# A hybrid mixer layer on eight cores: older keys weighed unmasked against a difference of values, copies moved to ScalarE, new orders of work

## The chip, the cores and the metric

One Trainium2 chip, all 8 cores, one program launched on each. A time is the device time of the slowest core in microseconds (us). TensorE (PE) multiplies matrices and writes to PSUM; VectorE (DVE), ScalarE (ACT) and GpSimd (POOL) do the elementwise work; SyncE (SP) issues nearly all transfers (DMAs). The engines run their own instruction streams in order and wait for each other through semaphores.

## The reference

One layer over x of 2048 tokens by 1024, in float32. The projection `h = x @ w_in` is split into a pooling mixer's input and gate, and queries, keys, values and gate of an attention mixer.

```python
def sliding_window_gqa(q, k, v, sinks, rel_bias):
    ...
    valid = (dist[None] >= 0) & (dist[None] < WINDOW) & (key_abs >= 0)
    ...
    scores = jnp.where(valid[None, :, None, None], scores + bias[None, None], NEG_INF)
    ...
    probs = jax.nn.softmax(jnp.concatenate([scores, sink], axis=-1), axis=-1)[..., :-1]
    out = jnp.einsum('bnhgqk,bnkhd->bnqhgd', probs.astype(v.dtype), vb)

def hybrid_layer(x, ln_g, ln_b, w_in, pool_w, pool_scale, sinks, w_out, rel_bias):
    h = x @ w_in
    u_pool, g_pool, q, k, v, g_attn = jnp.split(h, IN_SPLITS, axis=-1)
    y_pool = multiscale_pool(u_pool, pool_w, pool_scale) * jax.nn.silu(g_pool)
    y_attn = sliding_window_gqa(q, k, v, sinks, rel_bias) * jax.nn.silu(g_attn)
    y = jnp.concatenate([y_pool, y_attn], axis=-1) @ w_out
    return layer_norm(DEEPNORM_ALPHA * x + y, ln_g, ln_b)
```

WINDOW is 128: a query attends to itself and the 127 keys before it. There are 8 query heads of 64 over 2 key/value heads. The pooling mixer takes trailing means over 2, 4, 8 and 16 tokens, one width for each group of 128 channels, less the token, and a 128x128 linear map for each group.

## The kernel before

Each core does 256 tokens (2 blocks `b` of 128) and reads 128 tokens of halo, so 384 columns (`XT`). Every float32 factor is split in two: the high part is the value rounded to the matmul's format (a ScalarE copy to `float32r`), the low part is value minus high part (a subtract on VectorE or GpSimd), and a product is three matmuls: high by high, high by low and low by high.

**Tiles.** `w_in` is taken in 18 tiles of 128 columns: k, q0, q1, v (the head, computed while the input arrives), then u3, a0, a1, q2, q3, u2, u1, u0, a2, a3, p3, p2, p1, p0 (u: pooling input, p: pooling gate, a: attention gate, q: queries). A tile is 24 matmuls, in two halves `tile.X.0` and `tile.X.1` of 12. Its weights are `weights.i` (the DMA; a slot is free when the split of the tile six before is done), then `split.i`: the high part on ScalarE, the low part on VectorE or GpSimd by whose list holds `split.i`. The first half waits for that low part (`low_sem`) and for its PSUM bank, which the tile four before has used and another engine must have read (`wait_out_of`). `take.X` reads a finished tile out of PSUM: ScalarE copies the high part or the tanh, VectorE makes the low part or the gate. Eight slots of `w_out`, weights 18 to 25, follow.

**Attention.** There are four units `n`: (block, key/value head) = (0,0), (1,0), (0,1), (1,1). Queries go in runs of 64, each over a span of 192 keys. In score columns, the first 64 keys (old) and the last 64 (new) share places: for each query and place just one of the two is in the window. `scores.n.t` is 4 matmuls, `bias` adds the bias, `merge` takes the maximum of old and new, `max`, `exp`, `total`, `norm` make the softmax, `transpose` brings the 128 key places to the partitions (rows 0 to 63: the middle keys, rows 64 to 127: old or new), `high` and `low` split it into `pt_hi` and `pt_lo`. GpSimd's `band_high` and `band_low` zero the old ones in `band_hi` and `band_lo`. VectorE's `rest_high` and `rest_low` multiply rows 64 to 127 by a mask (part of `table`) that leaves only the old ones, and put both into `rest`. `weigh` is 6 matmuls: `band_hi` and `band_lo` against the values of middle and new keys (`v2`), `rest` against `v_rest`, the old values, doubled to both halves of the rows by `double`. `values` makes `v2`: it transposes the v tile (3 matmuls) and splits it. `copy`, `sum` and `gate` end a unit on ScalarE and VectorE, `mix` splits it for the output.

**Pooling.** `window.g` on GpSimd is g+1 adds and a short product; it waits for `pooled_ready` of the group before. `pooled.g` on VectorE makes the group's difference and waits for that window; ScalarE and GpSimd split it; `linear.g` multiplies; `gated.g` on VectorE, ScalarE, GpSimd gives the output's factor. `mix_p` and `mix_a` are one buffer each: the next `gated` or `gate` on VectorE waits until GpSimd has made the low part of the last.

**Output.** `out_part` goes over five parts: block 0, block 1 (left half of the columns), then the right half. A part is four slices in the order of `PAIRS` (1, 2, 3, 0). Slice 1 needs gated.3 and gated.2, slice 2 the attention of head 0, slice 3 that of head 1 (for block 0: `mix.2`), slice 0 `gated.0`.

**What sets the order.** Five written lists, one for each engine (`SYNC_ORDER` to `GPSIMD_ORDER`), are run in order after the head. A step that waits holds all that stands behind it on its engine. `low(n)` and `rest_of` wait on the use of their buffers; `band_lo`, `band_hi` and `rest` are single, so the masks of unit n wait for `weigh` of unit n-1 (`av_ready`).

Of the kernel before, what the change touches and what calls it, by code (L numbers as in the profile page):

```python
# [92 lines left out]
""")
TENSOR_ORDER = jobs("""
    tile.u3.0 tile.u3.1 tile.a0.0 values scores.0.0 scores.0.1 tile.a0.1 scores.1.0 tile.a1.0
    tile.a1.1 scores.1.1 tile.q2.0 tile.q2.1 transpose.0 tile.q3.0 tile.q3.1 tile.u2.0 tile.u2.1
    scores.2.0 tile.u1.0 scores.2.1 tile.u1.1 weigh.0 tile.u0.0 scores.3.0 tile.a2.0 tile.u0.1
    transpose.1 tile.a2.1 tile.a3.0 scores.3.1 tile.a3.1 tile.p3.0 tile.p3.1 transpose.2 weigh.1
    linear.3 tile.p2.0 tile.p2.1 tile.p1.0 transpose.3 linear.2 weigh.2 tile.p1.1 linear.1
    tile.p0.0 linear.0 tile.p0.1 weigh.3  # L100
""")
SCALAR_ORDER = jobs("""
    split.4 split.5 take.k take.v split.6 take.q0 take.q1 take.u3 values split.7 exp.0 split.8
    take.a0 norm.0 split.9 split.10 take.q2 split.11 high.0 take.a1 split.12 take.q3 exp.1
    take.u2 double maps split.13 take.u1 split.14 split.15 split.16 norm.1 pooled.3 pooled.2
    high.1 take.u0 copy.0 take.a2 exp.2 pooled.1 norm.2 take.a3 split.17 mix.0 take.p3 high.2
    exp.3 gated.3 copy.1 norm.3 split.18 take.p2 pooled.0 high.3 copy.2 mix.1 split.19 gated.2
    take.p1 split.20 take.p0 gated.1 split.21 mix.2 gated.0 copy.3 split.22 tail split.23 mix.3
    split.24 split.25
""")  # L110
VECTOR_ORDER = jobs("""
    split.4 take.k take.q0 take.q1 constants bias.0.0 bias.0.1 merge.0 max.0 values total.0
    bias.1.0 pooled.3 take.a0 bias.1.1 merge.1 split.9 split.10 max.1 take.q2 low.0 rest_high.0
    take.a1 take.q3 bias.2.0 rest_low.0 bias.2.1 merge.2 split.13 total.1 split.14 pooled.2 maps
    split.16 max.2 rest_high.1 pooled.1 sum.0 low.1 total.2 bias.3.0 bias.3.1 gate.0 take.a2
    merge.3 take.a3 rest_low.1 max.3 take.p3 split.17 gated.3 low.2 total.3 rest_high.2 sum.1
    rest_low.2 gate.1 pooled.0 split.18 take.p2 rest_high.3 low.3 gated.2 rest_low.3 sum.2
    take.p1 gated.1 gate.2 split.19 take.p0 split.20 gated.0 split.21 sum.3 split.22 gate.3
    split.23 split.24 tail split.25
""")  # L120
GPSIMD_ORDER = jobs("""
    split.5 split.6 window.3 split.7 split.8 split.11 split.12 band_low.0 band_high.0 window.2
    window.1 pooled.3 band_high.1 split.15 pooled.2 band_low.1 mix.0 pooled.1 band_high.2
    window.0 band_low.2 pooled.0 gated.3 mix.1 band_high.3 gated.2 band_low.3 gated.1 mix.2
    gated.0 mix.3
# [1120 lines left out]
```

## Time and profile before

| what | value |
|---|---|
| runs of the kernel | 106.94 and 107.32 us, median 107.13 |
| the profiled execution | 107.27 us; its span on the slowest core 105.5 us |
| spans of the eight cores | 104.2 to 105.5 us |
| granted clock of TensorE, mean by core | 0.981 to 0.993 of full speed |
| busy: PE, PEld, DVE, ACT, POOL | 94.2, 87.0, 80.7, 66.3, 53.6 us |
| transfers | 19.30 MB, mean 183 GB/s |

The span is from the core's first instruction to its last; 1.8 us of the execution lie around it. PEld is TensorE's weight load, which overlaps its matmuls. A matmul's busy time is pipelined with the next one's, so the distance from start to start tells its cost, not the mean duration.

### The profile page before, as it was taken

The numbers are of one execution on the slowest core, as the hardware profiler recorded it, in microseconds if no ns is written. First come the engines' busy times: TensorE is split into PE (matmuls) and PEld (weight loads), VectorE is DVE, ScalarE is ACT, GpSimd is POOL, SyncE is SP. The second block draws the span as 40 slices with busy tenths as digits, with TensorE's granted clock in tenths as the row PEclk, the third lists the DMA queues.
The fourth block names the chain that finished last, engine by engine and source line by source line (L and its number), as shares of the span: only waits on it lengthen the run. The fifth ranks groups of instructions, "written<-read, shape, count | busy, mean of one in ns | idle before, by whom it ended". The sixth has DMA issues, their size and how long they took to land. (4 is left out here: it accounts for less than half of the span.)

```text
span 105.5 us, 1857 instructions; the slowest of 8 cores (104.2 to 105.5 us)
## 1 busy us (share of the span) xinstructions
PE 94.2 (89%) x656; PEld 87.0 (82%) x656; DVE 80.7 (77%) x138; ACT 66.3 (63%) x146; POOL 53.6 (51%) x53
## 2 busy tenths in 40 slices
PE   4999779997999999999999999999879999999500
PEld 3687589996899999999989999999756878899400
DVE  1435364848699799998899999999999579359780
ACT  4327275969965999998999969996729360000020
POOL 1000300017999636999799999299584400005060
PEclk9999999999999999999999999999999999999996
DMA  1989999916899966798205998960019840000324
GB/s 43 233 194 299 290 298 332 313 63 88 139 320 320 342 245 196 155 273 292 84 0 141 264 278 294 364 256 3 0 16 278 317 185 0 6 0 0 144 90 163
DMA packets 7092, 19.30 MB, mean 183 GB/s; under 512 B 771, under 2 KB 2860, under 8 KB 6956
## 3 DMA queue, kind: packets, MB, share of 16 engines
q1 hardware_dynamic: 6940, 19.06, 60.3%
q10 hardware_dynamic: 144, 0.13, 0.4%
q8 instruction: 5, 0.08, 0.3%
q14 instruction: 3, 0.02, 0.1%
HBM read 18.13 MB, written 1.06 MB: 182 GB/s over the span
## 5 line engine op out<-in xcount | busy, mean ns | idle before, releaser
L473 PE MATMUL acc<-x_hi,w_hi 128*128 128x256 f32 (+5 forms) x136 | 37.4, 292 | 1.9 <-ACT w_hi L659 1.2
L473 PE MATMUL acc<-x_hi,w_lo 128*128 128x256 f32 (+5 forms) x136 | 36.4, 286 | 0.0
L473 PE MATMUL acc<-x_lo,w_hi 128*128 128x256 f32 (+5 forms) x136 | 36.3, 286 | 0.0
L473 PEld LDWEIGHTS acc<-x_hi,w_hi 128*128 128x128 f32 x136 | 25.4, 190 | 3.6 <-ACT w_hi L659 2.2
L473 PEld LDWEIGHTS acc<-x_lo,w_hi 128*128 128x128 f32 x136 | 25.6, 190 | 0.0
L473 PEld LDWEIGHTS acc<-x_hi,w_lo 128*128 128x128 f32 x136 | 25.6, 190 | 0.0
L1102 POOL TENSOR_TENSOR w_lo<-w_stage,w_hi 128x1024 fp32r<-128x1024 f32 x5 | 12.4, 2496 | 15.2 <-ACT w_hi L659 15.2
L659 ACT ACTIVATE w_hi<-w_stage 128x1024 fp32r<-128x1024 f32 x16 | 16.7, 1052 | 3.5 <-DMA w_stage<-weights 3.5
L848 DVE TENSOR_TENSOR w_lo<-w_stage,w_hi 128x1024 fp32r<-128x1024 f32 x11 | 14.0, 1277 | 3.0 <-ACT w_hi L659 2.9
L659 ACT ACTIVATE w_hi<-head_stage 128x1024 fp32r<-128x1024 f32 (+3 forms) x16 | 11.4, 723 | 1.7 <-DMA head_stage<-head 1.3
L594 PE MATMUL acc<-w_hi,mix_hi 128*128 128x512 f32 (+1 forms) x32 | 11.9, 370 | 0.7 <-POOL mix_lo L1161 0.6
L596 PE MATMUL acc<-w_hi,mix_lo 128*128 128x512 f32 (+1 forms) x32 | 11.7, 366 | 0.0
L595 PE MATMUL acc<-w_lo,mix_hi 128*128 128x512 f32 (+1 forms) x32 | 11.7, 365 | 0.0
L814 ACT ACTIVATE head_stage<-t_ps,rstd 128x192 f32<-128x192 f32 x2 | 0.7, 418 | 14.9 <-POOL rstd L1167 14.9
L1167 POOL TENSOR_TENSOR rstd<-var_eps,minus_half 128x1 f32<-128x1 f32 x2 | 2.4, 1195 | 14.7 <-DVE var_eps L1026 14.7
L659 ACT ACTIVATE x_hi<-head_stage 128x384 fp32r<-128x384 f32 x8 | 4.2, 526 | 7.4 <-DMA head_stage<-head 7.3
L594 PEld LDWEIGHTS acc<-w_hi,mix_hi 128*128 128x128 f32 x32 | 6.0, 188 | 2.5 <-DVE w_lo L848 1.0
L840 DVE TENSOR_TENSOR x_lo<-head_stage,x_hi 128x384 fp32r<-128x384 f32 x7 | 3.9, 558 | 4.8 <-ACT x_hi L659 4.6
L750 ACT ACTIVATE probs<-scores,neg_max 128x129 f32<-128x129 f32 x16 | 6.2, 392 | 1.1 <-DVE neg_max L916 1.1
L596 PEld LDWEIGHTS acc<-w_hi,mix_lo 128*128 128x128 f32 x32 | 6.0, 188 | 1.1
L595 PEld LDWEIGHTS acc<-w_lo,mix_hi 128*128 128x128 f32 x32 | 6.0, 188 | 1.0
L843 DVE TENSOR_TENSOR w_lo<-head_stage,w_hi 128x512 fp32r<-128x512 f32 x7 | 4.8, 693 | 1.9 <-ACT w_hi L659 1.8
(124 smaller groups left out, 206.0 us busy)
## 6 DMA issues: line engine op xcount, KB each, us to landing
w_stage<-weights SPq DMA_DIRECT2D x16, 512.0 KB, 8.5
head_stage<-weights SPq DMA_DIRECT2D x6, 512.0 KB, 8.9
head_stage<-head SPq DMA_DIRECT2D x4, 448.0 KB, 10.1
head_stage<-x_rows SPq DMA_DIRECT2D x1, 1024.0 KB, 11.8
head_stage<-head SPq DMA_DIRECT2D x4, 192.0 KB, 5.5
head_stage<-head SPq DMA_DIRECT2D x2, 256.0 KB, 5.4
head_stage<-head SPq DMA_DIRECT2D x4, 128.0 KB, 5.7
head_stage<-ln_g SPq DMA_DIRECT2D x1, 512.0 KB, 8.0
```

The costliest lines, as they stand in the source:

```text
L473: return mm(to, w[:, i % RING, k * P:(k + 1) * P], x[:, k, first:], start=start, stop=stop)
L594: mm(to, mix_hi[:, k, rows], w_hi[:, i % RING, cols], start=first, stop=False)
L595: mm(to, mix_hi[:, k, rows], w_lo[:, i % RING, cols], start=False, stop=False)
L596: last = mm(to, mix_lo[:, k, rows], w_hi[:, i % RING, cols], start=False, stop=final)
L659: copy = lambda o, i: nc.scalar.activation(o, i, ACT.Copy)
L750: last = nc.scalar.activation(probs[:, h, :], scores[:, g, h, SUB:], ACT.Exp, bias=neg_max[:, h:h + 1], accum_out=exp_sum[:, h:h + 1])
L814: nc.scalar.activation(resid[:, 1, cols], centred_part(0)[:, cols], ACT.Copy, scale=rstd[:, 1:2]).then_inc(scaled, 1)
L840: tt_(out=x_lo[:, k, :], in0=head_stage[:, k, 0:XT], in1=x_hi[:, k, :].bitcast(F32), op=ALU.subtract).then_inc(x_low, 1)
L843: tt_(out=w_lo[:, 0:HT, cols], in0=head_stage[:, k, XT:].rearrange("p (i c) -> p i c", i=HT), in1=w_hi[:, 0:HT, cols].bitcast(F32), op=ALU ...
L848: tt_(out=w_lo[:, i % RING, :], in0=staged(i), in1=w_hi[:, i % RING, :].bitcast(F32), op=ALU.subtract).then_inc(w_split_dve, 1)
L1102: tt_(out=w_lo[:, i % RING, :], in0=staged(i), in1=w_hi[:, i % RING, :].bitcast(F32), op=ALU.subtract).then_inc(w_split_pool, 1)
L1167: tt_(out=rstd[:, b:b + 1], in0=var_eps[:, b:b + 1], in1=minus_half[:, :], op=ALU.pow).then_inc(rstd_ready, 1)
```

## The change

It changes how the old keys are weighed. The probabilities of rows 64 to 127, old and new together, now meet the old values unmasked, and the masked new ones meet the new values less the old ones, so that the sum is the same: for a new key, p(v_new - v_old) + p v_old. For this VectorE makes `v_diff` (step `differ`), v shifted by 128 tokens less v, read from the v tile in PSUM and its copy in SBUF; `values` transposes it too, two matmuls more into `v_ps`, and splits four pieces where it split three. The mask leaves the table, and `rest_high`, `rest_low` and `rest` are gone. `pt_lo` becomes two buffers. Its rows 64 to 127 hold the low residue that `weigh` needs; its rows 0 to 63 are read by `band_low` and then overwritten by ScalarE (step `fill`) with the high rows 64 to 127 of `pt_hi`. `double` is two copies for three. `low(n)` now waits only for the `weigh` of unit n-2. `high(n)` waits for `fill(n-1)`.

All five orders are new. In SyncE's, the table goes ahead of weights.6, weights.7 ahead of the bias, and later weights change places. VectorE and GpSimd share the splits as before: GpSimd's are 5, 6, 7, 8, 11, 12 and 15.

```diff
 TENSOR_ORDER = jobs("""
-    tile.u3.0 tile.u3.1 tile.a0.0 values scores.0.0 scores.0.1 tile.a0.1 scores.1.0 tile.a1.0
+    tile.u3.0 values tile.u3.1 tile.a0.0 tile.a0.1 scores.0.0 tile.a1.0 scores.0.1 scores.1.0
...
-    linear.3 tile.p2.0 tile.p2.1 tile.p1.0 transpose.3 linear.2 weigh.2 tile.p1.1 linear.1
-    tile.p0.0 linear.0 tile.p0.1 weigh.3
+    tile.p2.0 linear.3 weigh.1 tile.p2.1 tile.p1.0 tile.p1.1 linear.2 transpose.3 linear.1
+    weigh.2 tile.p0.0 tile.p0.1 linear.0 weigh.3
...
+        v_diff = sb("v_diff", [P, T])
...
-        pt_lo = sb("pt_lo", [P, GQ, P], F32R)
+        pt_lo = [sb("pt_lo_a", [P, GQ, P], F32R), sb("pt_lo_b", [P, GQ, P], F32R)]
...
-        rest = sb("rest", [P, GQ, P], F32R)
...
-            return [(slice(0, P), slice(0, VB, 2), blocks),
+            steps = v_ps[:, 0:BLOCKS, :].rearrange("p b (g d) -> p b g d", g=KV)
+            return [(slice(0, SUB), slice(0, VB, 2), blocks[0:SUB]),
                     (slice(0, SUB), slice(1, VB, 2), blocks[SUB:P, 0:BLOCKS]),
-                    (slice(SUB, P), slice(1, VB, 2), blocks[0:SUB, 1:1 + BLOCKS])]
+                    (slice(SUB, P), slice(1, VB, 2), steps[0:SUB]),
+                    (slice(SUB, P), slice(2, VB, 2), steps[SUB:P])]
...
                 for b in range(1 + BLOCKS):
-                    last = nc.tensor.transpose(t_ps[:, b, :], v_t[:, b * P:(b + 1) * P], ident)
+                    nc.tensor.transpose(t_ps[:, b, :], v_t[:, b * P:(b + 1) * P], ident)
+                pe.wait_ge(v_differed, 1)
+                for b in range(BLOCKS):
+                    last = nc.tensor.transpose(v_ps[:, b, :], v_diff[:, b * P:(b + 1) * P], ident)
...
-                    last = mm(half(v_ps), v_rest[:, run, g, :], half(rest), start=False, stop=True)
+                    last = mm(half(v_ps), v_rest[:, run, g, :], half(pt_lo[n % 2]), start=False, stop=True)
...
+            def fill(n):
+
+                act.wait_ge(t_high, n + 1)
+                act.wait_ge(band_lo_ready, n + 1)
+                copy(pt_lo[n % 2][0:SUB, :, :], pt_hi[SUB:P, :, :].bitcast(F32)).then_inc(rest_ready, 1)
...
+            def differ():
+
+                dve.wait_ge(vu_copied, VU_TILES.index("v") + 1)
+                now = v_ps[:, :, :].rearrange("p b c -> p (b c)")[:, P:XT]
+                tt_(out=v_diff[:, :], in0=now, in1=v_t[:, 0:T], op=ALU.subtract).then_inc(v_differed, 1)
...
             def low(n):
                 dve.wait_ge(t_high, n + 1)
-                if n:
-
-                    dve.wait_ge(band_lo_ready, n)
-                    dve.wait_ge(rest_ready, 2 * n)
-                tt_(out=pt_lo[:, :, :], in0=t_ps[:, :, :], in1=pt_hi[:, :, :].bitcast(F32),
+                if n >= 2:
+
+                    dve.wait_ge(av_ready, n - 1)
+                tt_(out=pt_lo[n % 2][:, :, :], in0=t_ps[:, :, :], in1=pt_hi[:, :, :].bitcast(F32),
                     op=ALU.subtract).then_inc(t_low, 1)
-
-            def rest_of(n, pt, rows):
...
-                tt_(out=parts(rest[rows, :, :]), in0=parts(pt[SUB:P, :, :]).bitcast(F32), in1=after,
-                    op=ALU.mult).then_inc(rest_ready, 1)
```

Three places in the orders follow. The first is ScalarE just behind the head, before the change: two splits, then k (four copies), then v.

```order
L659 ACTIVATE w_hi<-w_stage 128x1024 [waits w_loaded1]
L659 ACTIVATE k<-acc 64x384 [waits tile_done]
L659 ACTIVATE k<-acc 64x384 x3
L659 ACTIVATE v_t<-v_ps 128x384 [waits tile_done]
L659 ACTIVATE w_hi<-w_stage 128x1024 [waits w_loaded2,tile_done]
```

The same place after it.

```order
L663 ACTIVATE w_hi<-w_stage 128x1024 [waits w_loaded1]
L663 ACTIVATE v_t<-v_ps 128x384 [waits tile_done]
L663 ACTIVATE k<-acc 64x384 [waits tile_done]
L663 ACTIVATE k<-acc 64x384 x3
L663 ACTIVATE w_hi<-w_stage 128x1024 [waits w_loaded2,tile_done]
```

v has moved ahead of k, and k's four copies stand one instruction later.

The second is VectorE around `merge.2`, `max.2`, `pooled.2`, `split.13` and `split.14`, before the change (`split.13` is the first `w_lo`; `head_stage<-win_a` is `pooled.2`; `merge.2` is the two rows on `scores,table_sb`).

```order
L907 TENSOR_SCALAR scores<-scores,table_sb 128x2x64 [waits biased]
L908 SCALAR_TENSOR_TENSOR scores<-scores,table_sb 128x4x64
L848 TENSOR_TENSOR w_lo<-w_stage,w_hi 128x1024 [waits w_high]
L924 RECIPROCAL inv_total<-exp_sum 128x4 [waits probs_ready,exp_ready]
L848 TENSOR_TENSOR w_lo<-head_stage,w_hi 128x1024 [waits w_high]
L979 SCALAR_TENSOR_TENSOR head_stage<-win_a,u_ext 128x256 [waits window_step]
```

The same place after it.

```order
L920 TENSOR_SCALAR scores<-scores,table_sb 128x2x64 [waits biased]
L921 SCALAR_TENSOR_TENSOR scores<-scores,table_sb 128x4x64
L929 TENSOR_REDUCE neg_max<-scores 128x4 [waits merged]
L973 SCALAR_TENSOR_TENSOR head_stage<-win_a,u_ext 128x256 [waits window_step]
L855 TENSOR_TENSOR w_lo<-w_stage,w_hi 128x1024 [waits w_high]
L855 TENSOR_TENSOR w_lo<-head_stage,w_hi 128x1024 [waits w_high]
```

`pooled.2`, with its wait for the window's steps, has moved from behind both splits to ahead of them, and `max.2` stands there too.

The third is ScalarE near the end of the lists, before the change: `gated.1`, `split.21`, `mix.2`, `gated.0`, `copy.3`, `split.22`.

```order
L659 ACTIVATE mix_hi<-mix_p 128x256 [waits mix_p_ready]
L659 ACTIVATE w_hi<-head_stage 128x1024 [waits w_loaded5,tile_done]
L659 ACTIVATE mix_hi<-mix_a 128x2x128 [waits mix_a_ready]
L659 ACTIVATE mix_hi<-mix_p 128x256 [waits mix_p_ready]
L659 ACTIVATE av_low<-v_ps 64x512 [waits av_summed,av_ready]
L659 ACTIVATE w_hi<-w_stage 128x1024 [waits w_loaded0,tile_done]
```

The same place after it, from `fill.3` on.

```order
L663 ACTIVATE pt_lo_b<-pt_hi 64x512 [waits band_lo_ready,t_high]
L727 ACTIVATE tanh_t<-acc 128x256 [waits gate_ready,tile_done]
L663 ACTIVATE mix_hi<-mix_p 128x256 [waits mix_p_ready]
L663 ACTIVATE mix_hi<-mix_a 128x2x128 [waits mix_a_ready]
L663 ACTIVATE w_hi<-head_stage 128x1024 [waits w_loaded5,tile_done]
L663 ACTIVATE w_hi<-w_stage 128x1024 [waits w_loaded0,tile_done]
L663 ACTIVATE av_low<-v_ps 64x512 [waits av_summed,av_ready]
L663 ACTIVATE mix_hi<-mix_p 128x256 [waits mix_p_ready]
```

`split.21`, `split.22` and `copy.3` now stand between `mix.2` and the last `gated.0`.

## Rows read from the trace of the kernel before

**Rows 1.** TensorE's timeline: start, us, instruction, count, [idle before, its releaser]

```profile
22.66 0.28 PE L473 MATMUL acc<-x_hi,w_hi 128*128 128x272 f32 x1
...
26.39 0.39 PE L473 MATMUL acc<-x_hi,w_hi 128*128 128x256 f32 x1 [0.61 <-DVE k L860]
...
27.94 0.49 PE L527 MATMUL t_ps<-table_sb,v_t 128*128 128x128 f32 x3
28.21 0.33 PE L543 MATMUL s_ps<-k,q 128*128 128x192 f32 x1
...
29.10 0.33 PE L543 MATMUL s_ps<-k,q 128*128 128x192 f32 x1 [0.23 <-DVE q L866]
...
37.69 0.60 PE L555 MATMUL t_ps<-table_sb,probs 128*128 128x128 f32 x4
...
53.46 0.66 PE L555 MATMUL t_ps<-table_sb,probs 128*128 128x128 f32 x4 [0.17 <-ACT probs L757]
...
61.58 0.60 PE L555 MATMUL t_ps<-table_sb,probs 128*128 128x128 f32 x4
...
74.40 0.36 PE L573 MATMUL v_ps<-band_hi,v 128*128 128x256 f32 x1 [0.33 <-POOL band_lo L1148]
...
75.17 0.39 PE L594 MATMUL acc<-w_hi,mix_hi 128*128 128x512 f32 x1
...
77.73 0.39 PE L596 MATMUL acc<-w_hi,mix_lo 128*128 128x512 f32 x1
78.73 0.47 PE L594 MATMUL acc<-w_hi,mix_hi 128*128 128x512 f32 x1 [0.61 <-POOL mix_lo L1161]
...
80.41 0.47 PE L594 MATMUL acc<-w_hi,mix_hi 128*128 128x512 f32 x1
```

**Rows 2.** VectorE's groups by line and shape: count, busy us, mean ns, idle before

```profile
L848 DVE TENSOR_TENSOR w_lo<-w_stage,w_hi 128x1024 fp32r<-128x1024 f32 x11 | 14.0, 1277 | 3.0 <-ACT w_hi L659 2.9
...
L942 DVE TENSOR_TENSOR rest<-pt_lo,table_sb 64x512 fp32r<-64x512 f32 x4 | 3.4, 858 | 0.1
...
L942 DVE TENSOR_TENSOR rest<-pt_hi,table_sb 64x512 fp32r<-64x512 f32 x4 | 2.8, 712 | 0.1
```

**Rows 3.** ScalarE's groups by line and shape

```profile
L659 ACT ACTIVATE pool_w_hi<-table_sb 128x512 fp32r<-128x512 f32 x1 | 0.6, 632 | 0.0
```

**Rows 4.** Timeline of ScalarE and of VectorE behind the head

```profile
23.08 1.98 ACT L659 ACTIVATE k<-acc 64x384 fp32r<-64x384 f32 x4
25.08 0.49 ACT L659 ACTIVATE v_t<-v_ps 128x384 f32<-128x384 f32 x1
25.47 1.05 ACT L659 ACTIVATE w_hi<-w_stage 128x1024 fp32r<-128x1024 f32 x1
...
24.07 2.26 DVE L860 TENSOR_TENSOR k<-acc,k 64x384 fp32r<-64x384 f32 x4 [1.59 <-ACT k L659]
...
42.02 0.69 DVE L932 TENSOR_TENSOR pt_lo<-t_ps,pt_hi 128x512 fp32r<-128x512 f32 x1
```

**Rows 5.** GpSimd's instructions by tile: duration min/median/max in ns, first and last start

```profile
L1148 POOL TENSOR_SCALAR_AFFINE_SELECT band_lo<-pt_lo x4: 656/750/1128, 45.7 to 73.5; 128x512 fp32r<-128x512 f32 x4
...
L1161 POOL TENSOR_TENSOR mix_lo<-mix_a,mix_hi x4: 734/1181/1712, 61.1 to 82.5; 128x256 fp32r<-128x256 f32 x4
L1138 POOL TENSOR_TENSOR mix_lo<-mix_p,mix_hi x4: 1172/1272/1534, 69.9 to 78.9; 128x256 fp32r<-128x256 f32 x4
```

**Rows 6.** Timeline of ScalarE and VectorE in the tail

```profile
78.86 0.60 ACT L659 ACTIVATE av_low<-v_ps 64x512 f32<-64x512 f32 x1
...
81.59 0.42 DVE L973 SCALAR_TENSOR_TENSOR mix_a<-av_sum,gate_a 128x256 f32<-128x256 f32 x1
```

**Rows 7.** GpSimd's groups by line and shape

```profile
L1102 POOL TENSOR_TENSOR w_lo<-w_stage,w_hi 128x1024 fp32r<-128x1024 f32 x5 | 12.4, 2496 | 15.2 <-ACT w_hi L659 15.2
```

**Rows 8.** GpSimd's timeline: first and last step of window.2

```profile
47.37 0.63 POOL L1123 TENSOR_TENSOR win_a<-u_ext 128x263 f32<-128x263 f32 x1
...
50.53 1.15 POOL L1129 TENSOR_TENSOR win_a<-win_a,table_sb 128x16 f32<-128x16 f32 x1
```

More of the change, by code:

```diff
@@ L101 @@
+    weigh.2 tile.p0.0 tile.p0.1 linear.0 weigh.3
 """)
 SCALAR_ORDER = jobs("""
[L103 to L107, printed above, removed]
@@ L108 @@
-    take.p1 split.20 take.p0 gated.1 split.21 mix.2 gated.0 copy.3 split.22 tail split.23 mix.3
-    split.24 split.25
+    split.4 split.5 take.v take.k split.6 take.q0 values take.q1 split.7 take.a0 double take.u3
+    split.8 exp.0 split.9 take.a1 split.10 norm.0 split.11 take.q2 high.0 split.12 take.q3
+    take.u2 exp.1 split.13 norm.1 take.u1 split.14 fill.0 split.15 high.1 pooled.3 exp.2
+    pooled.2 split.16 norm.2 copy.0 maps take.a2 split.17 take.a3 take.u0 split.18 fill.1
+    take.p3 high.2 exp.3 mix.0 copy.1 split.19 pooled.1 fill.2 norm.3 take.p2 gated.3 take.p1
@@ L110 @@
+    high.3 pooled.0 copy.2 mix.1 gated.2 split.20 fill.3 take.p0 gated.1 mix.2 split.21 split.22
+    copy.3 gated.0 split.23 tail mix.3 split.24 split.25
 """)
 VECTOR_ORDER = jobs("""
[L112 to L119, printed above, removed]
+    split.4 differ take.k take.q0 constants values take.q1 bias.0.0 take.a0 bias.0.1 merge.0
+    max.0 total.0 bias.1.0 split.9 take.a1 split.10 bias.1.1 merge.1 take.q2 max.1 low.0
@@ L120 @@
+    pooled.3 take.q3 total.1 bias.2.0 bias.2.1 merge.2 max.2 pooled.2 split.13 split.14 total.2
+    bias.3.0 low.1 bias.3.1 merge.3 split.16 max.3 take.a2 sum.0 maps take.a3 gate.0 pooled.1
+    low.2 split.17 total.3 take.p3 pooled.0 gated.3 split.18 sum.1 split.19 take.p2 gate.1
+    gated.2 low.3 take.p1 sum.2 gated.1 gate.2 take.p0 split.20 gated.0 split.21 sum.3 split.22
+    split.23 gate.3 split.24 split.25 tail
 """)
 GPSIMD_ORDER = jobs("""
-    split.5 split.6 window.3 split.7 split.8 split.11 split.12 band_low.0 band_high.0 window.2
@@ L123 @@
-    window.1 pooled.3 band_high.1 split.15 pooled.2 band_low.1 mix.0 pooled.1 band_high.2
-    window.0 band_low.2 pooled.0 gated.3 mix.1 band_high.3 gated.2 band_low.3 gated.1 mix.2
-    gated.0 mix.3
+    split.5 split.6 split.7 split.8 window.3 split.11 band_low.0 band_high.0 split.12 window.2
+    pooled.3 split.15 band_high.1 band_low.1 pooled.2 window.1 window.0 band_low.2 band_high.2
+    pooled.1 mix.0 gated.3 band_high.3 pooled.0 band_low.3 gated.2 mix.1 gated.1 mix.2 gated.0
+    mix.3
@@ L152 @@
 C_IDENT = C_FIRST + GROUPS * HALO
-C_REST = C_IDENT + P
-C_POOL = C_REST + SUB
+C_POOL = C_IDENT + P
 TABLE = C_POOL + GROUPS * P
@@ L804, in maps @@
                 copy(pool_w_hi[:, :], pool_w_sb).then_inc(pool_w_high, 1)
-            run = {"split": split, "take": take, "values": values, "double": double, "exp": exp, "norm": norm, "high": high, "copy": copy_low, "mix": mix,
+            run = {"split": split, "take": take, "values": values, "double": double, "exp": exp, "norm": norm, "high": high, "fill": fill, "copy": copy_low, "mix": mix,
                    "pooled": pooled_part, "gated": gated, "maps": maps, "tail": tail}
@@ L1200, in shape_constants @@
     mask[0] = NEG_INF
-    after = (np.arange(P)[:, None] % SUB > np.arange(SUB)[None, :]).astype(np.float32)
-    return onehot, np.eye(P, dtype=np.float32), mask, first, after
+    return onehot, np.eye(P, dtype=np.float32), mask, first
 def kernel(x, ln_g, ln_b, w_in, pool_w, pool_scale, sinks, w_out, rel_bias):
@@ L1220 @@
     weights = np.concatenate([tiles[HT:].reshape(NT - HT, P, D), slots])
-    onehot, identity, mask, first, after = shape_constants()
+    onehot, identity, mask, first = shape_constants()
     sinks = np.asarray(sinks)[0].reshape(KV, 2, 1, 2, 1)
@@ L1232 @@
         "x_rows": x[c * T:(c + 1) * T].reshape(BLOCKS, P, D).transpose(1, 0, 2),
-        "table": np.concatenate([sinks, scale, mask[c], first[c], identity, after, maps], 1),
+        "table": np.concatenate([sinks, scale, mask[c], first[c], identity, maps], 1),
         "bias_consts": np.concatenate([rel_ext, onehot], 1),
```

42 lines of the change are left out of this document (15 added, 27 removed).

## The prediction

> **What bounds the kernel now.** I read the timeline of TensorE first, asking where a matmul starts later than the stream allows, then what stood ahead of the late one on the other engines. The stream starts a 256-column matmul every 0.12 us and a 512-column one every 0.23 us. A late start shows as idle time plus a refill: from 77.73 to 78.73 two starts are 1.00 us apart where 0.23 would do, so 0.77 is lost, of which the row calls 0.61 idle; I add the same 0.16 to the other idle times [rows 1]. Lost: 0.77 before the first gate tile (26.39), 0.39 before scores (29.10), 0.33 before a transpose (53.46), 0.49 before the last weigh (74.40), 0.77 at 78.73 and 0.2 at 80.41 (a slice of four contraction tiles takes 1.40: 75.17 to 78.73 less 0.77, halved; here the distance is 1.68 with its refill). Sum 2.96 us. All else from 22.66 to the last matmul is TensorE at its rate; ahead of 22.66 and behind the last matmul nothing changes. The profiled execution took 107.27 us, of which its span is 105.5 and 1.8 lies around it; the median of the runs is 107.13, so the sum below is made against a run that was 0.14 slower than the median.
>
> So the whole prize is 2.96 us, less what the change adds to TensorE: two transposes. Three take 0.27 (27.94 to 28.21) [rows 1], two 0.18. Ceiling: 107.27 - 2.96 + 0.18 = 104.5 us.
>
> **The arithmetic that moves.** Eight multiplies by the mask leave VectorE: 4 x 0.712 + 4 x 0.858 = 6.3 us [rows 2]. In their place ScalarE copies 64x512 four times; the nearest row, 128x512 from SBUF, is 0.63 [rows 3], so 2.5 us. That is its upper end too, 0.7 with a hop; half the rows may make it cheaper, and nothing makes an added copy cost less than nothing. I take 0.6. The doubling of v is two copies for three with as many columns; `values` is four pieces for three on both engines, one more of at most 0.5 each (four k copies of 384 columns take 1.98, four k subtracts 2.26) [rows 4]. None of this is TensorE's time: it pays only where one of the six waits hangs on it. VectorE's 6 us are therefore worth far less than 6.
>
> The page "SBUF — State Buffer" of the Trainium skill (section "Who interferes with whom") says that a VectorE instruction with two SBUF inputs blocks GpSimd's reads, and that ScalarE waits for nobody. The mask multiplies were such instructions, the copies are not. The rows agree in kind: the same subtract of GpSimd takes from 0.73 to 1.71 us [rows 5]. By the rule GpSimd's tail would run at its shortest durations; that is the first rival.
>
> **The start (22.7 to 29).** ScalarE now takes v before k. That is the 0.39 from 25.08 to 25.47 moved ahead of the k copies of 23.08; VectorE's k follows them, so k's low part, which released the tile at 26.39, comes 0.39 later and the tile starts at about 26.8 [rows 1, 4]. `values` now stands before it, in the middle of u3. It needs v's difference: v_t at 23.5, a subtract of 128x256 (0.42 by VectorE's gate [rows 6], 0.56 by a k subtract), so 24.1 at the latest; TensorE arrives at 22.66 plus half a tile of 272 columns, 1.5, so 24.15, and has three transposes ahead of it. No wait. It needs the identity from the table, which its first use at 27.94 never waited for; the use is now 3.8 earlier, and the issue one weight transfer earlier, the table a quarter smaller. If the table or the difference were late, TensorE would idle anyway before 26.8, so up to 0.7 costs nothing. TensorE is 0.4 later at this tile but has 0.27 less to do behind it: **+0.13**. Weights.7 moves ahead of the bias in SP's queue, into a stretch where SP only waited; the bias is used some 2 us later than before, so I cost it at zero.
>
> **The scores and transposes (29 to 60).** The scores now follow a whole gate tile, so q's low part is ready: **-0.39**. The transpose at 53.46 waited for ScalarE's norm.1. That stood behind split.16 and now stands behind split.13: three splits of about 1 us (1.05 [rows 4]) fall away ahead of it, and transpose.1 finds its probabilities: **-0.33**.
>
> One wait may be new. VectorE's order puts pooled.2, which waits for GpSimd's window.2, ahead of split.13, and TensorE's a3 needs split.13. When does TensorE get there? Before, everything up to p3 was done at 61.58 [rows 1]; after, at 61.58 + 0.13 - 0.39 - 0.33 = 61.0, and p3, a3, a2's second half lie between: 2.87 + 2.87 + 1.44, so a3 starts at 53.8 (a pass of 12 matmuls is 1.44: 26.39 to 27.94 less the refill). GpSimd: band_low.0 comes behind low.0. Transpose.0 starts at 26.8 plus four tiles (11.5) plus four scores (0.45 to 0.5 each: 28.21 to 29.10 less the loss), 40.2 where it was 37.69; low.0 ended 5.0 behind it (42.71) [rows 1, 4], now I take 4.5, an estimate from the steps that stand between in ScalarE's new list: 44.7. Two masks of 0.66 to 1.13 [rows 5], then split.12 (2.4 to 2.5 [rows 7]) end at 48.7, then window.2: three adds and the short product. Before, it took 47.37 to 51.68, 4.3 us; an undisturbed add takes 0.63, so 2.5 with the hops is the other end [rows 8]. Near 3.0, as VectorE has only scores work there: 51.7. Then pooled.2 and split.13 (0.4 + 1.2 [rows 2, 6]): 53.3, between 52.7 and 54.7. TensorE at 53.8 meets it or waits up to 0.9; I take **+0.1**.
>
> **The last weigh.** It waited at 74.40 for GpSimd's mask of the low part. Now the mask is followed by a ScalarE copy of 0.6, but weigh.2 to weigh.3 holds tile p0 and a linear map, 3.2 us, against band_high.3 0.66, pooled.0 1.2, band_low.3 0.66, the copy 0.6: 3.1. Just covered: **-0.49**, at worst -0.3.
>
> **The tail.** This is where the gain is partly given back. The bands are one buffer, so GpSimd stands at band_high.3 until weigh.2 ends (call it W). Then come, in its order, 0.66 + pooled.0 1.0 + 0.66 + gated.2 1.2 + mix.1 0.9 = W + 4.4 [rows 5] (pooled is the same subtract as mix_lo). VectorE's gate.2 needs mix.1 (one mix_a): 0.5 with the hop [rows 6], ScalarE's mix.2 0.4 (v_t, with half as many columns again, is followed 0.39 later [rows 4]): W + 5.3. ScalarE then has split.21, split.22 and copy.3 (0.96 + 0.96 + 0.5 from start to start) ahead of gated.0: W + 7.7; it takes 0.4, GpSimd's low part 1.3: W + 9.5 with hops [rows 4, 5, 6]. VectorE's half is done at W + 6.9 and waits. TensorE needs it after p0 2.87, linear 0.36, weigh.3 0.70 and three slices 4.2: W + 8.15. So 1.3 is lost at the fourth slice, in place of 0.77 + 0.2: **+0.3**. In the order before gated.0 followed directly on VectorE, and the splits came later.
>
> Sum: 0.13 - 0.39 - 0.33 + 0.1 - 0.49 + 0.3 = -0.68 us: 106.6 against 107.27, 0.6%. That would read as no change by the 2% (2.14 us) that a measurement of this kernel can tell.
>
> **Rivals.**
> 1. *The tail runs free* (0.20). GpSimd's subtracts go at their minimum, 0.73 and 1.17 [rows 5], and the chain ends at W + 8.6: lost there 0.45. Sum -1.5: 105.7; with nothing lost at all, 104.5. For it: 6 us of contending VectorE work gone. Against: in the tail itself VectorE still runs two-input splits, and the two ScalarE splits stand in the way whatever GpSimd does.
> 2. *Slower: VectorE sits behind window.2* (0.18). If window.2 takes its old 4.3 us and starts 0.5 late, split.13 comes at 55.1, 1.3 later than TensorE. Sum -0.68 - 0.1 + 1.3 = +0.5: 107.8, and 108.3 if split.14 and the tail slip too. It decides from the point where window.2 ends past 52.2. For it: the old duration. Against: the old one lay beside two splits.
> 3. *The waits only change places* (0.12). v before k delays ScalarE's q, exp and norm, and norm.0 has, in my walk, 0.1 us to spare before transpose.0. A slip of 0.7 there eats the gain: 107.3.
>
> The forecast itself: 0.50. **Range:** 105.1 to 108.0; it takes in rivals 2 and 3 and most of 1. Faster by over 2% means under 105.0, which only the best part of rival 1 reaches: 0.08. Slower by over 2% is over 109.3, more than rival 2 gives: 0.05. Within 2%: 0.87.
>
> **What would show it.** TensorE's late starts after 22.66: one near 26.8 of about 0.7; none at the scores, none at transposes 1 to 3 and the weighs; at most 0.3 before a3 near 53.8; then one of 1 us or more at the fourth slice of the output, with ScalarE's gated.0 behind two splits, and a short one at the third. VectorE 5 to 6 us less busy, ScalarE 2 more. I am wrong if TensorE stands at transpose.0, at a3 for over 1 us, or if the output slices have no wait.

## The result and the profile after

The changed kernel takes 105.64 us (median of 11 runs, 104.97 to 107.26), the kernel before 106.91 beside it (10 runs): a ratio of 0.9873, interval 0.9843 to 0.9904, so 1.3% or some 1.3 us faster. The forecast was 0.68 us. Some executions of a kernel run up to some per cent longer with a lower clock on some cores: ratios leave them out, medians and extremes keep them, so a ratio need not be the quotient of the two medians. The profiled execution took 105.7 us with a span of 104.0, against 107.27 and 105.5.

The profile's summary of the kernel after, busy times: VectorE has lost 6.1 us, GpSimd 4.6, ScalarE has gained 2.9, TensorE 0.5.

```profile
PE 94.7 (91%) x658; PEld 88.7 (85%) x658; DVE 74.6 (72%) x132; ACT 69.2 (67%) x150; POOL 49.0 (47%) x53
```

TensorE's timeline after, on the slowest core, read as [rows 1]: start, us, instruction, count, [idle before, releaser].

```profile
24.80 0.38 PE L531 MATMUL v_ps<-table_sb,v_diff 128*128 128x128 f32 x2
...
26.89 0.39 PE L474 MATMUL acc<-x_hi,w_hi 128*128 128x256 f32 x1 [0.22 <-DVE k L867]
...
32.14 0.33 PE L547 MATMUL s_ps<-k,q 128*128 128x192 f32 x1 [0.25 <-DVE q L873]
...
50.81 0.60 PE L559 MATMUL t_ps<-table_sb,probs 128*128 128x128 f32 x4
...
54.26 0.30 PE L474 MATMUL acc<-x_hi,w_hi 128*128 128x256 f32 x1
...
73.77 0.29 PE L577 MATMUL v_ps<-band_hi,v 128*128 128x256 f32 x1
...
78.43 0.40 PE L600 MATMUL acc<-w_hi,mix_lo 128*128 128x512 f32 x1
78.96 0.47 PE L598 MATMUL acc<-w_hi,mix_hi 128*128 128x512 f32 x1
```

Three late starts are left: 0.38 before tile a0 (26.89), 0.41 at the second scores tile (32.14), 0.30 at the fourth slice (78.96 less 78.43 less 0.23). Transpose.1 (50.81), a3 (54.26), the last weigh (73.77) have none. In the way of the prediction's list, "lost" being how much later a matmul starts than the stream would have it (before and after on each one's slowest core, 4 and 3):

| where | before | forecast | after | old orders, new arithmetic |
|---|---|---|---|---|
| tile a0 | 0.77 | 0.72 | 0.38 | 0.16 |
| scores | 0.39 | 0 | 0.41 | 0.22 |
| transpose.1 | 0.33 | 0 | 0 | 0.28 |
| a3 | 0 | 0.1 | 0 | 0 |
| last weigh | 0.49 | 0 | 0 | 0.50 |
| output slices | 0.98 | 1.3 | 0.30 | 0 |
| sum, us | 2.96 | 2.1 | 1.09 | 1.16 |

The forecast's 0.72 is its start at 26.8, less 22.66 and the 3.4 of tile u3 and five transposes. The last column is an experiment below. From 22.98, where the first tile behind the head starts, to the last matmul the kernel after takes 74.26 us, before 76.03: 1.77 less. The losses went down by 1.87; the 0.1 between the two is about what the two added transposes take (24.80; the next matmul starts 0.13 behind them). Over the eight cores the medians of that stretch are 75.85 and 74.26. The two profiled executions differ by less than 1.77, by 1.57, for in the one after the head happened to take longer (22.98 against 22.66).

### The profile page after: what moved, and what is told of

Its sections match the earlier page's. It is cut to its first block, busy times and chain, and to the rows that moved or that the text cites. A ratio compares the mean times of both kernels' runs of the same rounds, so it can differ in the third digit from the quotient of the medians.

```text
span 104.0 us, 1856 instructions; the slowest of 8 cores (102.9 to 104.0 us)
## 1 busy us (share of the span) xinstructions
PE 94.7 (91%) x658; PEld 88.7 (85%) x658; DVE 74.6 (72%) x132; ACT 69.2 (67%) x150; POOL 49.0 (47%) x53
## 4 chain that ended last, share of the span: by engine, by line
PE 65%; DMA 8%; DVE 8%; SPq 4%; ACT 4%; POOL 4%; issue 2%; DVEq 0%; ACTq 0%
PE acc L474 37%; DMA head_stage<-head 8%; PE acc L598 5%; PE acc L600 5%; PE acc L599 5%; SPq L387 4%; ACT w_hi L663 2%; PE v_ps L474 2%; PE s_ps L547 2%; PE t_ps L559 2%; DVE v L893 2%; PE s_ps L548 1%; DVE q L873 1%; POOL mix_lo L1132 1%; DVE head_stage L1030 1%
## 5 line engine op out<-in xcount | busy, mean ns | idle before, releaser
L474 PEld LDWEIGHTS acc<-x_hi,w_hi 128*128 128x128 f32 x136 | 25.9, 193 | 1.9 <-ACT w_hi L663 1.2
L474 PEld LDWEIGHTS acc<-x_lo,w_hi 128*128 128x128 f32 x136 | 26.1, 193 | 0.0
```

Of the source, the lines that this page charges most:

```text
L474: return mm(to, w[:, i % RING, k * P:(k + 1) * P], x[:, k, first:], start=start, stop=stop)
```

## Experiments

Each was timed against the kernel before. Three chips were used. On one (before: 106.37 us) ran the changed kernel, the arithmetic alone, the orders alone and both hand moves; on a second (106.32) the mended tail, the two kernels with two adds more and the last experiment on the scores; on a third (106.51) the changed kernel again, each hand move by itself and the mended tail again. Losses and the stretch (from the first tile behind the head to the last matmul) are from one profiled execution of each.

**The changed kernel itself**, twice, as a measure for the others on its chip.

> The changed kernel itself, on the chip and in the rounds of the next three, so that they are compared with it and not only with the kernel before. Expected ratio to before 0.987, within 0.984 to 0.990; TensorE's waits after the head about 1.1 us in sum (0.4 before the first gate tile, 0.4 before the second scores step of unit 0, 0.3 at the fourth slice of the output).

105.31 us, ratio 0.9901 (0.9867 to 0.9935). All eight cores show the same three late starts, 0.37 to 0.40, 0.38 to 0.41 and 0.23 to 0.30.

> The changed kernel again, on the chip of its three neighbours, as their common measure: ratio 0.987 to 0.990, late starts of TensorE of 0.4 before tile a0, 0.4 at the second scores tile, 0.2 to 0.3 at the fourth slice.

105.38 us, ratio 0.9893 (0.9839 to 0.9947); the same three on nearly all cores.

**The arithmetic alone: the new way of weighing under the old orders.**

```diff
 SCALAR_ORDER (as before, and)
+    fill.0 behind double, fill.1 behind mix.0, fill.2 behind norm.3, fill.3 ahead of take.p0
 VECTOR_ORDER (as before, and)
+    differ behind take.k
-    rest_high.0 rest_low.0 ... rest_high.3 rest_low.3
```

> The new arithmetic under the old orders: the five lists of the kernel before, less the mask multiplies, with differ behind take.k on VectorE and fill behind double, mix.0, norm.3 and ahead of take.p0 on ScalarE. Theory A (the gain comes from the arithmetic: VectorE's two-input mask multiplies no longer hold up GpSimd): the subtracts of GpSimd that lay beside them fall to about 0.75 us, the waits in the output fall from 0.98 to 0.5 us or less, ratio 0.990 to 0.995 with the early waits left as they were. Theory B (the gain comes from the orders, the arithmetic only makes them possible): the waits in the output stay at 0.9 us or more, the fill adds 0.3 to 0.6 us before weigh.3, ratio 1.000 to 1.006.

105.59 us, ratio 0.9926 (0.9907 to 0.9945). Three quarters of the gain is there with no order changed, and the ratio is theory A's; theory B, 1.000 or above, falls. Its losses stand in the table's last column (core 5); two of its rows:

```profile
52.28 0.66 PE L558 MATMUL t_ps<-table_sb,probs 128*128 128x128 f32 x4
...
73.25 0.36 PE L576 MATMUL v_ps<-band_hi,v 128*128 128x256 f32 x1 [0.34 <-ACT pt_lo_b L662]
```

The transpose has no idle time in its row, but the matmul before it started at 51.89, so it comes 0.27 late; seven of the eight cores show this. The last weigh waits as before, now for the copy that `fill.3` makes. The output slices wait for nothing. GpSimd's subtracts in the tail of the same core:

```profile
69.01 0.74 POOL L1131 TENSOR_TENSOR mix_lo<-mix_p,mix_hi 128x256 fp32r<-128x256 f32 x1
...
71.02 0.75 POOL L1131 TENSOR_TENSOR mix_lo<-mix_p,mix_hi 128x256 fp32r<-128x256 f32 x1
...
73.90 0.74 POOL L1131 TENSOR_TENSOR mix_lo<-mix_p,mix_hi 128x256 fp32r<-128x256 f32 x1 [1.52 <-ACT mix_hi L662]
75.15 1.17 POOL L1154 TENSOR_TENSOR mix_lo<-mix_a,mix_hi 128x256 fp32r<-128x256 f32 x1 [0.51 <-ACT mix_hi L662]
```

In the kernel before the same four took 1.19, 1.17, 1.53 and 1.71. The first two had lain beside mask multiplies. The last two had started behind a VectorE split that was running; the splits are still there, but the third subtract now starts 0.2 ahead of the split that it meets, and that split takes 1.61.

So the tail's gain is the arithmetic's, the transpose's and the weigh's are the orders'. For these 0.8 the orders pay 0.2 at tile a0, 0.2 at the scores and 0.3 at the fourth slice. By the runs the two kernels, on one chip, differ by 0.28 us, less than their intervals can tell apart; in the traces the stretch is 74.46 to 75.02 over the eight cores (median 74.56) under the old orders, and 74.24 to 74.36 (74.27) in the changed kernel beside it, so the 0.3 is there, though the waits listed make only 0.1 of it.

**The orders alone: the old arithmetic under the new orders.**

```diff
 SCALAR_ORDER (as after, and)
-    fill.0 fill.1 fill.2 fill.3
 VECTOR_ORDER (as after, and)
-    differ
+    rest_high.n rest_low.n behind low.0, low.1, total.3 and low.3
```

> The old arithmetic under the new orders: no differ, no fill, the mask multiplies put back on VectorE behind low.0, low.1, total.3 and low.3. Theory A: GpSimd's subtracts of the tail are again 1.2 us or more where a multiply lies beside them, and VectorE's 6.3 us more make it late as well: waits in the output 0.9 us or more, ratio 0.995 to 1.005. Theory B: ratio 0.985 to 0.990, as the changed kernel's or better by its two transposes.

112.38 us, ratio 1.0566 (1.0530 to 1.0601): neither theory had this. Late starts cost core 3 some 5.9 us, half of it in one place, and a lower clock behind that wait (last section) costs more. TensorE, then VectorE ahead of it:

```profile
68.89 0.58 PE L472 MATMUL acc<-x_hi,w_hi 128*128 128x256 f32 x1 [2.75 <-DVE gate_p L873]
```

```profile
66.23 1.10 DVE L941 TENSOR_TENSOR rest<-pt_hi,table_sb 64x512 fp32r<-64x512 f32 x1
67.36 1.02 DVE L941 TENSOR_TENSOR rest<-pt_lo,table_sb 64x512 fp32r<-64x512 f32 x1
68.42 0.42 DVE L873 SCALAR_TENSOR_TENSOR gate_p<-tanh_t,acc 128x256 f32<-128x256 f32 x1
```

A gate tile waits 2.75 for the PSUM bank that `gate_p` reads out, and 2.1 of multiplies stand ahead of it. Where I put the multiplies is my choice, so this does not price the orders; it shows only that with the multiplies at these places the new orders are slower.

**Both hand moves: q1's take ahead of `values`, and gated.0 ahead of split.22 on ScalarE.**

```diff
 SCALAR_ORDER
-    take.q0 values take.q1
+    take.q0 take.q1 values
...
-    split.21 split.22 copy.3 gated.0
+    split.21 gated.0 split.22 copy.3
 VECTOR_ORDER
-    take.q0 constants values take.q1
+    take.q0 take.q1 constants values
```

> The changed kernel with two moves: take.q1 ahead of values on ScalarE and VectorE, and gated.0 ahead of split.22 and copy.3 on ScalarE. If the wait before the second scores step is q1 standing behind values, and the wait at the fourth slice is gated.0 standing behind a split and a copy on ScalarE, both go: 0.7 us less than the changed kernel, ratio to before near 0.980. If the fourth slice waits for GpSimd's own queue (mix.2 ahead of gated.0), only the first goes: 0.4 us less, near 0.983. Values comes 0.8 us later, so VectorE's k, values and the first scores could pass the wait on: then nothing is gained at all.

105.84 us, ratio 0.9961 (0.9942 to 0.9980): 0.6 us slower by the ratios than the changed kernel beside it (0.9901), where 0.7 or 0.4 us less, or nothing, was expected. Each move by itself:

> The changed kernel with q1's take alone moved ahead of `values` on ScalarE and VectorE. Theory S (the wait only passes from q1's low part to the scores bank that VectorE's first bias frees, which still stands behind `values`): 0.4 lost at the third scores tile in place of the second, the time within 0.2 us of the changed kernel. Theory N: 0.4 to 0.5 us slower, by a gate tile that comes late.

105.30 us, ratio 0.9870 (0.9822 to 0.9919). Its VectorE and TensorE, core 5:

```profile
29.82 0.86 DVE L893 TENSOR_TENSOR v<-v_ps,v 64x256 fp32r<-64x256 f32 x2
30.71 0.56 DVE L909 SCALAR_TENSOR_TENSOR scores<-s_ps,bias 128x384 f32<-128x384 f32 x1
```

```profile
31.41 0.33 PE L547 MATMUL s_ps<-k,q 128*128 128x192 f32 x1 [0.22 <-DVE scores L909]
```

The second scores tile now starts in time and the third is 0.38 late: it waits for the scores bank, which VectorE's first bias frees, and that bias stands behind the same `values`. Theory S holds.

> The changed kernel with gated.0 alone moved, ahead of split.22 on ScalarE. Theory S (ScalarE then stands for VectorE's gated.0, and copy.3 and with it gate.3 and mix.3 slip by 0.6 to 0.8): the fourth slice 0.1 us earlier, the slice that needs mix.3 0.6 us late, the time 0.4 to 0.5 us above the changed kernel, which is the whole loss of the kernel with both moves. Theory N (the loss of that kernel came from q1): the same time as the changed kernel.

105.98 us, ratio 0.9932 (0.9891 to 0.9973): 0.4 us above the changed kernel of its chip (0.9893) by the ratios, whose intervals overlap. The traces tell them apart: the stretch is 75.00 to 76.60 over the eight cores against 74.09 to 74.40. ScalarE, then VectorE and TensorE, core 5:

```profile
75.82 0.42 ACT L663 ACTIVATE mix_hi<-mix_p 128x256 fp32r<-128x256 f32 x1 [0.75 <-DVE mix_p L986]
76.15 1.04 ACT L663 ACTIVATE w_hi<-w_stage 128x1024 fp32r<-128x1024 f32 x1
77.22 0.59 ACT L663 ACTIVATE av_low<-v_ps 64x512 f32<-64x512 f32 x1
```

```profile
77.84 0.85 DVE L957 TENSOR_TENSOR av_sum<-v_ps,av_low 64x256 f32<-64x256 f32 x2 [0.77 <-ACT av_low L663]
78.72 2.36 DVE L855 TENSOR_TENSOR w_lo<-w_stage,w_hi 128x1024 fp32r<-128x1024 f32 x2
81.00 0.42 DVE L967 SCALAR_TENSOR_TENSOR mix_a<-av_sum,gate_a 128x256 f32<-128x256 f32 x1
```

```profile
82.73 0.50 PE L598 MATMUL acc<-w_hi,mix_hi 128*128 128x512 f32 x1 [0.46 <-POOL mix_lo L1155]
```

ScalarE stands 0.75 for VectorE's gated.0, so copy.3, the last sum, the last gate and mix.3 all slip, and the later slice that needs mix.3 is 0.63 late where the changed kernel lost nothing; the idle time is 0.46 to 0.49 on all eight cores. In the kernel with both moves the same slice is 0.63 to 0.76 late on every core. Theory S again: the loss of that kernel is this one.

**The tail mended the other way: gated.0 between split.22 and copy.3, gate.3 ahead of split.23**, twice.

```diff
 SCALAR_ORDER
-    split.22 copy.3 gated.0
+    split.22 gated.0 copy.3
 VECTOR_ORDER
-    split.22 split.23 gate.3
+    split.22 gate.3 split.23
```

> The changed kernel with two swaps in the tail: on ScalarE gated.0 between split.22 and copy.3, on VectorE gate.3 ahead of split.23. Theory T (the 0.3 us at the fourth slice of the output is ScalarE's gated.0 standing behind copy.3, and the 0.63 that appeared one slice later when it was moved ahead of split.22 too was copy.3 pushed back, with gate.3 behind two splits on VectorE): gated.0's ScalarE copy starts 0.5 to 0.6 us earlier, mix.3 no later than in the changed kernel, no late start in the output slices, ratio near 0.987. Rival U (GpSimd's subtract for gated.0 now meets VectorE's split and stretches from 0.74 to 1.2 or more): the fourth slice still starts 0.15 to 0.3 us late, ratio 0.989 to 0.991.

105.08 us, ratio 0.9868 (0.9833 to 0.9904).

> The changed kernel with gated.0 between split.22 and copy.3 on ScalarE and gate.3 ahead of split.23 on VectorE, beside the changed kernel on one chip. If the 0.1 us that its trace no longer shows at the fourth slice is all that it saves: 0.1 us under the changed kernel, a ratio 0.001 lower, inside the noise. If the first comparison's 0.3 us was real: 0.3 us under it.

105.34 us, ratio 0.9884 (0.9845 to 0.9924), beside 105.38 of the changed kernel. ScalarE and GpSimd of the first, core 6:

```profile
76.12 0.40 ACT L663 ACTIVATE mix_hi<-mix_p 128x256 fp32r<-128x256 f32 x1
```

```profile
76.60 1.28 POOL L1132 TENSOR_TENSOR mix_lo<-mix_p,mix_hi 128x256 fp32r<-128x256 f32 x1 [0.41 <-ACT mix_hi L663]
```

The copy comes 2.52 behind the first slice, 0.6 earlier than in the changed kernel (3.13), but GpSimd's subtract now lies beside VectorE's split and takes 1.28. The fourth slice is still 0.21 late, as rival U has it, though both ratios are below U's 0.989. The time cannot be told from the changed kernel's.

**What VectorE's operands cost: two adds of 64x512 more ahead of the third sum, once with both inputs in SBUF, once with one in PSUM.** Their results are not used; else the kernels are the changed one.

```diff
                 low_part = av_low[:, :, :].rearrange("p m (h q) -> p m h q", h=2)
...
+                if n == 2:
+                    for i in range(2):
+                        tt_(out=scores[0:HD, i, :, 0:P], in0=v_ps[0:HD, :, :], in1=av_low[:, :, :], op=ALU.add)
```

The other has `gate_a[0:HD, 0:2, :]` in place of `v_ps`.

> The changed kernel with two more VectorE adds of 64x512 ahead of the third sum (some 1.5 us, into a stretch where VectorE stood idle for 1.15), both inputs in SBUF, their results unused. Theory C (GpSimd's work stretches while VectorE reads two SBUF operands): GpSimd's band_low.3 takes 1.1 where it took 0.66, and gated.2's subtract 1.2 or more where it took 0.75, so fill.3 and gated.1 come 0.7 to 1 us later than in the changed kernel; a late start of 0.3 to 0.8 at the last weigh or the third slice, ratio 0.993 to 1.000. Theory L (only the length of VectorE's queue counts): the durations on GpSimd stay 0.66 and 0.75, and this kernel's time equals that of its twin with one input in PSUM.

> The twin of the kernel with two more VectorE adds of 64x512 ahead of the third sum: the same adds at the same place, one input in PSUM in place of SBUF. Theory C: GpSimd's durations stay at 0.66 and 0.75; only VectorE's own queue is longer, gated.1 at most 0.4 us late; ratio 0.990 to 0.993, 0.3 to 0.8 us faster than its twin. Theory L: the same time as its twin within 0.15 us.

Both inputs in SBUF: 106.28 us, ratio 0.9975 (0.9948 to 1.0002). One in PSUM: 105.12 us, ratio 0.9894 (0.9857 to 0.9931), as the changed kernel's on the other two chips (0.9901 and 0.9893). VectorE's adds and GpSimd beside them, both in SBUF:

```profile
71.48 2.12 DVE L957 TENSOR_TENSOR scores<-gate_a,av_low 64x512 f32<-64x512 f32 x2
```

```profile
71.96 1.12 POOL L1145 TENSOR_SCALAR_AFFINE_SELECT band_lo<-pt_lo_b 128x512 fp32r<-128x512 f32 x1
73.05 1.15 POOL L1135 TENSOR_TENSOR mix_lo<-mix_p,mix_hi 128x256 fp32r<-128x256 f32 x1
```

```profile
74.43 0.39 PE L577 MATMUL v_ps<-band_hi,v 128*128 128x256 f32 x1 [0.64 <-DVE av_sum L960]
```

One input in PSUM:

```profile
70.66 1.27 DVE L957 TENSOR_TENSOR scores<-v_ps,av_low 64x512 f32<-64x512 f32 x2
```

```profile
71.13 0.66 POOL L1145 TENSOR_SCALAR_AFFINE_SELECT band_lo<-pt_lo_b 128x512 fp32r<-128x512 f32 x1
71.76 0.74 POOL L1135 TENSOR_TENSOR mix_lo<-mix_p,mix_hi 128x256 fp32r<-128x256 f32 x1
```

1.27 us more of VectorE's time costs nothing here; the same adds with both inputs in SBUF cost 1.2 us by the medians and 0.9 by the ratios, 0.8 of it at the last weigh. GpSimd's two instructions grow from 0.66 to 1.12 and from 0.74 to 1.15, nearly as theory C has it; but the weigh's releaser is VectorE, whose adds took 2.12 and held up the sum that frees `v_ps`. That is not the price of a second input in SBUF by itself: the shortest mask multiply of the same shape, with both inputs there too, took 0.69 in the kernel before, an add with one input in PSUM took 0.67, and these took 1.07 and 1.13. Expected was GpSimd's delay: both engines pay, and here VectorE's half decided. Theory L falls.

**The scores again: q1's take and the first bias both ahead of `values`.**

```diff
 SCALAR_ORDER
-    take.q0 values take.q1 split.7 take.a0 double take.u3 split.8 exp.0
+    take.q0 take.q1 values split.7 take.a0 take.u3 split.8 double exp.0
 VECTOR_ORDER
-    take.q0 constants values take.q1 bias.0.0 take.a0
+    take.q0 take.q1 constants bias.0.0 values take.a0
```

> The changed kernel with q1's take, and on VectorE the first bias of the scores, ahead of `values` on both engines; the doubling of v moves behind u3's take and split.8 on ScalarE. Theory Q (0.4 us at the second or third scores tile is VectorE's `values` standing ahead of two things, q1's low part and the bias that frees a scores bank; taking q1 alone past it only moved the wait from one to the other): no late start of TensorE among the four scores tiles, the time 0.4 us below the changed kernel's 105.3, ratio near 0.986. Rival R (the doubling, now held until VectorE has done `values`, delays exp.0 and norm.0): a new late start of 0.4 us or more before transpose.0 or a later gate tile, ratio 0.990 or above.

Two of the six runs took 107.87 and 108.17 us, the second of them profiled, and the other four 112.56 to 113.1, for which nothing here shows a cause, so no ratio is given; it is slower by over 2 us. The scores tiles have no late start, as theory Q says, and transpose.0 is 2.2 to 2.5 late on every core. VectorE, GpSimd and TensorE of core 2:

```profile
32.95 2.14 DVE L920 TENSOR_SCALAR scores<-scores,table_sb 128x128 f32<-128x128 f32 x1
```

```profile
32.61 2.39 POOL L1096 TENSOR_TENSOR w_lo<-head_stage,w_hi 128x1024 fp32r<-128x1024 f32 x1
```

```profile
41.68 1.12 PE L559 MATMUL t_ps<-table_sb,probs 128*128 128x128 f32 x4 [2.07 <-ACT probs L758]
```

VectorE's first instruction of `merge.0`, 0.29 in the changed kernel, takes 2.14 and ends at 35.09; GpSimd's split, which began before it because split.8 had moved forward on ScalarE, ends at 35.00. Behind it stand the rest of merge, then max, exp, norm and the transpose. Core 1 shows the same with the order turned: there the first instruction of merge began ahead of that split and took 0.64, and the second, with two inputs in SBUF, began 0.04 behind the split's start and took 2.64 in place of 0.48. Rival R named the delay at transpose.0 but not this cause. The page "SBUF — State Buffer" of the Trainium skill (section "Who interferes with whom") says that a VectorE `tensor_scalar` can use both port pairs, and that whoever was issued first keeps the shared one for its whole instruction; the two ends on core 2, 0.09 apart, agree.

## Why the prediction was right or wrong

The direction, the range and the reading as no change by the 2% were right; the size was forecast at half (0.68 us of some 1.3). Most of the miss is one term, the tail, and a second term, the scores, failed the other way. Term by term:

- **The start, +0.13: too high, about -0.1.** Tile a0 starts 3.91 behind the first tile (26.89 less 22.98) where it was 3.73, so 0.18 later and not 0.4; less the 0.27 of transposes that no longer stand behind it, -0.09. v's copy stands ahead of k's for its full 0.39 (23.18 to 23.57), but it could begin 0.20 behind the first tile, where k's copies had begun 0.42 behind it [rows 4]: on that core they had stood behind a ScalarE split that ended just as they began, and whose weights ScalarE had waited 0.89 for. So the copies of k begin 0.59 behind the first tile, 0.17 later and not 0.39. The 0.77 before is core 4's; other cores before lost 0 to 0.96 here, so this term is the least certain.
- **The scores, -0.39: wrong.** The first scores tile waits for nothing, as forecast. The step that failed is "q's low part is ready": it is for q0, not for q1. VectorE, after:

```profile
29.24 0.99 DVE L893 TENSOR_TENSOR v<-t_ps,v 64x384 fp32r<-64x384 f32 x2
30.25 0.86 DVE L893 TENSOR_TENSOR v<-v_ps,v 64x256 fp32r<-64x256 f32 x2
31.13 0.86 DVE L873 TENSOR_TENSOR q<-acc,q 64x256 fp32r<-64x256 f32 x2
```

  I walked tile by tile for TensorE, and did not ask what now stood ahead of the second take: 1.9 us of `values`, and `constants` ahead of it (0.9, from 28.36). The experiments show a second wait behind it (the scores bank) and a third behind that (GpSimd's split against merge).
- **Transpose.1, -0.33: right**, though before only core 4 had that wait. Under the old orders with the new arithmetic seven cores had it, so there the new order is worth it on nearly all.
- **a3, +0.1: it was 0.** `window.2`, GpSimd after:

```profile
48.33 0.63 POOL L1117 TENSOR_TENSOR win_a<-u_ext 128x263 f32<-128x263 f32 x1
...
50.68 0.22 POOL L1123 TENSOR_TENSOR win_a<-win_a,table_sb 128x16 f32<-128x16 f32 x1
```

  2.6 us, near the lower end of 2.5 to 4.3 [rows 8]. Rival 2 needed its end past 52.2; it was 50.9.
- **The last weigh, -0.49: right.** Fill.3 began at 72.93 and took 0.63, so it was done 0.2 ahead of the weigh at 73.77.
- **The tail, +0.3: wrong in sign, it was -0.68.** The chain was the right one, its durations were not. GpSimd and ScalarE, after:

```profile
72.72 0.74 POOL L1132 TENSOR_TENSOR mix_lo<-mix_p,mix_hi 128x256 fp32r<-128x256 f32 x1
73.42 0.74 POOL L1155 TENSOR_TENSOR mix_lo<-mix_a,mix_hi 128x256 fp32r<-128x256 f32 x1
74.62 0.74 POOL L1132 TENSOR_TENSOR mix_lo<-mix_p,mix_hi 128x256 fp32r<-128x256 f32 x1 [0.46 <-ACT mix_hi L663]
75.32 1.72 POOL L1155 TENSOR_TENSOR mix_lo<-mix_a,mix_hi 128x256 fp32r<-128x256 f32 x1
78.08 0.74 POOL L1132 TENSOR_TENSOR mix_lo<-mix_p,mix_hi 128x256 fp32r<-128x256 f32 x1 [1.04 <-ACT mix_hi L663]
```

```profile
75.08 1.04 ACT L663 ACTIVATE w_hi<-head_stage 128x1024 fp32r<-128x1024 f32 x1
76.03 1.05 ACT L663 ACTIVATE w_hi<-w_stage 128x1024 fp32r<-128x1024 f32 x1
77.10 0.60 ACT L663 ACTIVATE av_low<-v_ps 64x512 f32<-64x512 f32 x1
77.60 0.40 ACT L663 ACTIVATE mix_hi<-mix_p 128x256 fp32r<-128x256 f32 x1
```

  With W, the end of weigh.2, at 70.71: mix.1 ended at W + 3.45 (forecast 4.4), ScalarE came to gated.0 at W + 6.9 (7.7), GpSimd made its low part in 0.74 (1.3), and the slice started at W + 8.25 (9.5). TensorE needed it at W + 7.95. The queue of two splits and copy.3 ahead of gated.0 is there and GpSimd stands 1.04 for it, as forecast. The step that failed is the price of GpSimd's subtracts: I had taken 0.9 to 1.3 for each, from the middle of the durations in [rows 5], and they ran at 0.74. Only the one beside VectorE's split took 1.72.

The terms as measured sum to -1.57 against -0.68; the stretch became 1.77 shorter, and where the 0.2 between lies is not shown. Of the signs named ahead, the late start near 26.8 was half the size, the one at the fourth slice 0.30 and not over 1, and the short one at the third did not come; VectorE lost 6.1 us (5 to 6 were named) and ScalarE gained 2.9 (2 was named).

In the tail this is rival 1, which I gave 0.20. Its 105.7 is within 0.1 of the median, partly by luck: it kept the scores' gain, which did not come, and the start's cost, which did not come either. The page "SBUF — State Buffer" of the Trainium skill (section "Who interferes with whom") stated the rule on two SBUF inputs, and the argument I set against it (VectorE's splits are in the tail) was true of one subtract out of the five shown. The pair of experiments on the operands shows what such inputs cost in this tail: 0.8 us of TensorE's time for two adds.

How much of the 1.3 us each part made: on the chip that ran both, the arithmetic under the old orders gives 0.8 of 1.1, and the traces give the orders the other 0.3. That the arithmetic's gain comes from GpSimd and VectorE no longer holding each other up, and not from VectorE's shorter list, is supported by the pair (time on VectorE is free there, SBUF operands are not) and by the shorter subtracts under the old orders; it is not shown for each place where a multiply stood. What remains open is the start, where the cores before differ among themselves by as much as the term.
